# One form of the mixer's inverse by DMA, and a modulation whose GpSimd sums are split for one wide product per feed-forward pass

## What was changed

Modulation in the feed-forward: GpSimd folds into a buffer of its own, so that the load of the next `w_ada` slab waits only for the first of the three sums. It then splits the 256 sums into a high and a low part by four more operations (times 4097, two subtractions, and the rest), and copies a selector `step_pick` that has a column of ones at the place of this step. TensorE does one product of 512 columns (both parts side by side), which adds the sums over partitions into row `step` of bank 7. The two one-column products and the blank product over the gate bank (`long_zeros`) go; the first clear of bank 7 stays. At the end of the second feed-forward VectorE copies the 20 rows out and TensorE turns them into columns with four small products. The four steps in the MLP stay as they were.

Mixer: the block inversion writes through a transposed view, so that only `t_mat` goes to DRAM and back; TensorE makes `tt_mat` from it with eight transposes, and VectorE copies these out of PSUM. The mask product of the first level moves from GpSimd to VectorE, and the clearing of the padding to behind the modulation loop.

```diff
@@ sync engine
             def modulation(step, late=False):
+                if late:
                     sp.wait_ge(*at("ada_free", step))
+                elif not isinstance(step, int) or step:
+                    sp.wait_ge(*at("ada_part", step * 7 - 5))
                 sp.dma_start(ada_raw[:, :, :], rows["w_ada_2"][:, :, bass.ds(step * 256, 256)]).then_inc(S("ada_loaded"), 16)
@@ GpSimd
+            ps_(pool.memset(step_line[:, :], 0.0))
+            ps_.sync()
+            ps_(pool.memset(step_line[:, ADA_EARLY - 1:ADA_EARLY], 1.0))
+            pool.memset(step_line[:, 2 * ADA_EARLY - 1:2 * ADA_EARLY], SPLIT).then_inc(S("pads"), 1)
...
+            def modulation(step, name):
+                flat = ada_raw[:, :, :].rearrange("p k m -> p (k m)")
+                fold, parts = ada_fold[name], ada_parts[name]
+                pool.wait_ge(*at("ada_loaded", step * 16 + 16))
+                pool.tensor_tensor(ada_raw[:, :, :], ada_raw[:, :, :], c_act[:, :].unsqueeze(2).to_broadcast([P, KT, 256]),
+                                   ALU.mult).then_inc(S("ada_part"), 1)
+                pool.wait_ge(*at("ada_part", step * 7 + 1))
+                pool.tensor_tensor(fold[:, :], flat[:, 0:1024], flat[:, 1024:2048], ALU.add).then_inc(S("ada_part"), 1)
+                pool.wait_ge(*at("ada_part", step * 7 + 2))
+                pool.tensor_tensor(fold[:, 0:512], fold[:, 0:512], fold[:, 512:1024], ALU.add).then_inc(S("ada_part"), 1)
+                pool.wait_ge(*at("ada_part", step * 7 + 3))
+                pool.tensor_tensor(fold[:, 0:256], fold[:, 0:256], fold[:, 256:512], ALU.add).then_inc(S("ada_part"), 1)
+                pool.wait_ge(*at("ada_part", step * 7 + 4))
+                pool.tensor_tensor(fold[:, 256:512], fold[:, 0:256], step_line[:, 2 * ADA_EARLY - 1:2 * ADA_EARLY].to_broadcast([P, 256]),
+                                   ALU.mult).then_inc(S("ada_part"), 1)
+                pool.wait_ge(*at("ada_part", step * 7 + 5))
+                pool.tensor_tensor(fold[:, 512:768], fold[:, 256:512], fold[:, 0:256], ALU.subtract).then_inc(S("ada_part"), 1)
+                pool.wait_ge(*at("ada_part", step * 7 + 6))
+                if not isinstance(step, int) or step:
+                    pool.wait_ge(*at("ada_taken", step))
+                pool.tensor_tensor(parts[:, 0, :], fold[:, 256:512], fold[:, 512:768], ALU.subtract).then_inc(S("ada_part"), 1)
+                pool.tensor_copy(step_pick[:, :], step_line[:, bass.ds(step * -1 + (ADA_EARLY - 1), ADA_EARLY)])
+                pool.wait_ge(*at("ada_part", step * 7 + 7))
+                pool.tensor_tensor(parts[:, 1, :], fold[:, 0:256], parts[:, 0, :].bitcast(F32), ALU.subtract)\
+                    .then_inc(S("ada_free"), 1)
...
             with pool.Fori(0, FF_STEPS - 2) as i:
-                modulation(i + 1)
+                modulation(i + 1, "ffn1")
+            pool.wait_ge(*at("ada_taken", FF_STEPS - 1))
+            pool.memset(qkvp[:, :, 0:3], 0.0).then_inc(S("pads"), 1)
...
-                pool.wait_ge(*at("mix_evac", 9))
-                pool.tensor_tensor(tiles(b_mat, UNITS), tiles(lt_mat, UNITS),
-                                   spread(con[:, C["levels"] + (FIRST_LEVEL + 1) * P:C["levels"] + (FIRST_LEVEL + 2) * P], UNITS),
-                                   ALU.mult).then_inc(S("inv_b"), 1)
                 pool.wait_ge(*at("blocks_inverted", 1))
-                pool.dma_start(tt_diagonal, tiles(inverse_blocks, BLOCK)).then_inc(S("blocks_stored"), 16)
-                pool.wait_ge(*at("blocks_inverted", 2))
-                pool.dma_start(t_diagonal, tiles(turned_blocks, BLOCK)).then_inc(S("t_stored"), 16)
+                pool.dma_start(t_diagonal, tiles(inverse_blocks, BLOCK)).then_inc(S("blocks_stored"), 16)
                 pool.wait_ge(*at("conv4_done", 12))
                 pool.wait_ge(*at("blocks_stored", 16))
-                pool.dma_start(tiles(tt_mat, UNITS), tt_whole).then_inc(S("tt_loaded"), 16)
-                pool.wait_ge(*at("t_stored", 16))
                 pool.dma_start(tiles(t_mat, UNITS), t_whole).then_inc(S("t_loaded"), 16)
@@ VectorE
                 dve.wait_ge(*at("ada_taken", ADA_EARLY))
+                dve.tensor_copy(ada_rows, ps[7][0:ADA_EARLY, :]).then_inc(S("ada_rows"), 1)
                 g, r = VECS["b_ada_2"]
                 n = 2 * ADA_EARLY
-                st(dve.tensor_tensor(ada[:, 0:n], ps[7][:, 0:n], vec[:, g * P + r:g * P + r + n], ALU.add))
+                dve.wait_ge(*at("ada_cols", 1))
+                st(dve.tensor_tensor(by_half(ada[:, 0:n]), ps[7][:, 0:n].rearrange("p (m s) -> p m s", m=2),
+                                     by_half(vec[:, g * P + r:g * P + r + n]), ALU.add))
...
-                t = tiles(inverse_blocks, BLOCK)
+                t = tiles(inverse_blocks, BLOCK).rearrange("q b a -> q a b")
...
-                dve.wait_ge(*at("blocks_inverted", 1))
-                dve.tensor_copy(tiles(turned_blocks, BLOCK), t.rearrange("q a b -> q b a")).then_inc(S("blocks_inverted"), 1)
...
             evac(10, mpad[:, 2:4, 2:2 + T])
+            between_halves(con[:, C["levels"] + (FIRST_LEVEL + 1) * P:C["levels"] + (FIRST_LEVEL + 2) * P])
...
             evac(12, cb[:, 2:4, :])
-            dve.wait_ge(*at("tt_loaded", 16))
-            dve.wait_ge(*at("t_loaded", 16))
+            for b in range(2):
+                dve.wait_ge(*at("t_turned", b + 1))
+                dve.tensor_copy(tt_mat[:, b * 512:(b + 1) * 512], ps[2 + b][:, :]).then_inc(S("inv_t"), 1)
@@ TensorE
+            def modulate(step, name):
+                pe.wait_ge(*at("ada_free", step + 1))
+                pe.matmul(ps[7][0:ADA_EARLY, :], step_pick[:, :], ada_parts[name].rearrange("p a t -> p (a t)"), start=False, stop=False, skip_group_check=True)\
+                    .then_inc(S("ada_taken"), 1)
...
+            def turn_rows():
+                pe.wait_ge(*at("ada_rows", 1))
+                for half in range(2):
+                    for part in range(2):
+                        mm = pe.matmul(ps[7][:, half * ADA_EARLY:(half + 1) * ADA_EARLY],
+                                       ada_rows[:, part * T + half * P:part * T + (half + 1) * P], ident[0:ADA_EARLY, 0:ADA_EARLY],
+                                       start=(half == 0 and part == 0), stop=(part == 1), skip_group_check=True)
+                mm.then_inc(S("ada_cols"), 1)
...
                     pe.wait_ge(*at("x_in", 4))
+                    long_zeros(ps[7])
...
                     deep(i * 3 + (s + 2), slab=s + 2, begin=begin)
-                    modulate(i + (0 if name == "ffn1" else FF_STEPS - 1))
-                    pe.wait_ge(*at(name + "_gate", i + 2))
-                    long_zeros(gate_bank)
+                    modulate(i + (0 if name == "ffn1" else FF_STEPS - 1), name)
...
+                    if name == "ffn2" and m == 3:
+                        turn_rows()
...
             square_sums("n2")
-            long_zeros(ps[5])
...
-            pe.wait_ge(*at("tt_loaded", 16))
             pe.wait_ge(*at("t_loaded", 16))
+            for b in range(2):
+                for u in range(4 * b, 4 * b + 4):
+                    mm = pe.transpose(unit(ps[2 + b], u % 4), unit(t_mat, u), ident)
+                mm.then_inc(S("t_turned"), 1)
```

More of the change, by code:

```diff
@@ L62 @@
 ADA_EARLY = ADA_STEPS - ADA_MLP
+SPLIT = 4097.0
 _at = 0
@@ L194 @@
     "scale_rows": (("qk_row", 1), ("short_row", 1), ("o_row", 1)),
-    "block_moves": (("tt_blank", 16), ("lt_stored", 16), ("blocks_loaded", 16), ("blocks_stored", 16), ("tt_loaded", 16)),
-    "t_moves": (("t_blank", 16), ("t_stored", 16), ("t_loaded", 16)),
+    "block_moves": (("t_blank", 16), ("lt_stored", 16), ("blocks_loaded", 16), ("blocks_stored", 16), ("t_loaded", 16)),
     "conv_steps": (("conv_mid", 2), ("conv_done", 1)),
@@ L200 @@
     "sums": (("n1_stat", 1), ("n2_stat", 1), ("qk_stat", 1), ("short_stat", 1), ("o_stat", 1), ("n3_stat", 1),
-             ("g_stat", 1), ("f_stat", 1), ("lat_stat", 1), ("ln_stat", 1), ("y_stat", 1), ("x3_stat", 1), ("z_stat", 1)),
+             ("ada_cols", 1), ("g_stat", 1), ("f_stat", 1), ("lat_stat", 1), ("ln_stat", 1), ("y_stat", 1), ("x3_stat", 1), ("z_stat", 1)),
     "row_banks": (("gate_row", 2), ("z_bank", 4)),
     "row_reads": (("gate_kept", 2), ("z_sq", 4)),
-    "row_steps": (("blocks_inverted", 2), ("mo_half", 1), ("g_add", 3), ("gate_ready", 1), ("z_total", 2)),
+    "row_steps": (("blocks_inverted", 1), ("mo_half", 1), ("ada_rows", 1), ("g_add", 3), ("gate_ready", 1), ("z_total", 2)),
     "roots": (("n1_std", 1), ("n2_std", 1), ("qk_std", 1), ("short_std", 1), ("o_std", 1), ("n3_std", 1),
@@ L305, in two_blocks @@
         raw = sb("raw", [P, SLOTS, SLAB])
+        step_line = sb("step_line", [P, 2 * ADA_EARLY])
+        step_pick = sb("step_pick", [P, ADA_EARLY], F32R)
         wh = sb("wh", [P, SLOTS, SLAB], F32R)
@@ L448, in two_blocks @@
         y_eps, z_eps, scale_m = kr, kr_raw, ps[6][:, T:2 * T]
```

(81 more changed lines are left out.)

## The computation

```python
def swiglu_ffn(x, w_in, w_out):
    gate, up = jnp.split(x @ w_in, 2, axis=-1)
    return (jax.nn.silu(gate) * up) @ w_out

# in the gated delta rule, for every head and chunk
    lower = jnp.where(strict, jnp.einsum('bhncd,bhnsd->bhncs', k_beta, k) * decay, 0.0)
    rhs = jnp.concatenate([v_beta, k_beta * jnp.exp(g)[..., None]], axis=-1)
    sol = lax.linalg.triangular_solve(lower, rhs, left_side=True, lower=True, unit_diagonal=True)

# first block
        h = h + 0.5 * swiglu_ffn(rmsnorm(h, ffn1_norm[layer]), ffn1_w_in[layer], ffn1_w_out[layer])
        ...                                            # the mixer: h = h + mixer(rmsnorm(h))
        h = h + 0.5 * swiglu_ffn(rmsnorm(h, ffn2_norm[layer]), ffn2_w_in[layer], ffn2_w_out[layer])
    return rmsnorm(h, final_norm)

# second block
    c_act = jax.nn.silu(c)
        mod = c_act @ w_ada[l] + b_ada[l]              # 1024 x 6144: "the modulation"
        shift1, scale1, gate1, shift2, scale2, gate2 = [m[:, None, :] for m in jnp.split(mod, 6, axis=-1)]
        h = rms_norm(x, g_pre_mix[l]) * (1.0 + scale1) + shift1
        ...
```

## Baseline

| | before |
|---|---|
| device time, median of 3 | 1004.71 us (1003.38 to 1006.36) |
| profiled execution | 1007.52 us, its span 1005.7 us |
| busy: TensorE, VectorE, GpSimd, ScalarE | 976.8, 785.7, 513.3, 501.5 us |
| granted clock of TensorE | 0.991 of full speed |
| chain that ended last, shares | TensorE 76%, VectorE 12%, GpSimd 4%, issue 3% |
| one feed-forward pass, 78.07 to 95.88 us | 17.81 us: TensorE busy 17.81, VectorE 10.86, GpSimd 10.19, ScalarE 6.80 |
| in the second feed-forward, 414.60 to 432.50 us | 17.90 us: TensorE busy 17.90, VectorE 14.94, GpSimd 12.52, ScalarE 7.64 |
| in its second pass | GpSimd's last sum ends at 405.85 us, the modulation's products come at about 414.3 us |
| mixer, between the twelfth slab's products and the inverse | 302.05 to 303.14 us, 1.09 us of issue in the chain |

### Its profile

How to read it: one execution, slowest core, us unless ns; L and a number is a source line. 1 busy time by engine, 2 the same in 40 slices (tenths; PEclk the granted TensorE clock), 3 DMA queues, 4 the chain that set the end, 5 groups by cost and what they waited for, 6 DMA issues and landing times.

```text
span 1005.7 us, 18801 instructions
## 1 busy us (share of the span) xinstructions
PE 976.8 (97%) x7638; PEld 928.3 (92%) x7638; DVE 785.7 (78%) x808; ACT 501.5 (50%) x587; POOL 513.3 (51%) x306
## 2 busy tenths in 40 slices
PE   8999999999979999999999999999989999999997
PEld 7999999999978899999999999988979979999996
DVE  5666867699986579888687779998978888778764
ACT  7443343377542464433434756667657454343432
POOL 4575757610145027667577699999940104314400
PEclk9999999999989999999999999999989999999999
DMA  8967777745362267686776475572235617676641
GB/s 270 353 236 258 243 231 233 245 128 172 102 181 79 84 215 252 212 273 224 243 248 218 130 206 158 133 224 84 85 106 191 205 47 248 220 251 197 213 163 42
DMA packets 166814, 191.17 MB, mean 190 GB/s; under 512 B 10702, under 2 KB 155676, under 8 KB 166636
## 3 DMA queue, kind: packets, MB, share of 16 engines
q1 hardware_dynamic: 165580, 186.13, 57.2%
q0 software_dynamic: 1008, 4.18, 1.5%
q10 hardware_dynamic: 176, 0.15, 0.1%
HBM read 187.70 MB, written 2.75 MB: 189 GB/s over the span
## 4 chain that ended last, share of the span: by engine, by line
PE 76%; DVE 12%; POOL 4%; issue 3%; ACT 2%; SPq 1%; DMA 1%; ACTq 0%; DVEq 0%; POOLq 0%
PE ps L2095 47%; PE ps L2139 11%; PE ps L2147 9%; DVE wl L1362 3%; POOL work L839 2%; DVE ps L1772 2%; POOL con L836 2%; PE ps L2327 1%; ACT wh L870 1%; PE ps L2378 1%; PE ps L2191 1%; SPq L567 1%; POOL work L832 1%; PE ps L2167 1%; PE ps L2251 1%
## 5 line engine op out<-in xcount | busy, mean ns | idle before, releaser
L2095 PE MATMUL ps<-xh,wh 128*128 128x256 f32 x1208 | 341.6, 283 | 8.0 <-DVE work L1389 5.1
L2095 PE MATMUL ps<-xl,wh 128*128 128x256 f32 x1208 | 337.0, 279 | 0.0
L2095 PE MATMUL ps<-xh,wl 128*128 128x256 f32 x1208 | 336.9, 279 | 0.0
L1367 DVE TENSOR_TENSOR wl<-raw,wh 128x2048 fp32r<-128x2048 f32 x78 | 244.3, 3132 | 64.1 <-ACT wh L876 64.0
L2095 PEld LDWEIGHTS ps<-xh,wh 128*128 128x128 f32 x1208 | 228.2, 189 | 14.4 <-issue 7.0
L2095 PEld LDWEIGHTS ps<-xh,wl 128*128 128x128 f32 x1208 | 229.5, 190 | 0.0
L2095 PEld LDWEIGHTS ps<-xl,wh 128*128 128x128 f32 x1208 | 228.2, 189 | 0.5
L876 ACT ACTIVATE wh<-raw 128x2048 fp32r<-128x2048 f32 x78 | 149.6, 1918 | 143.5 <-PE ps L2095 125.6
L1362 DVE TENSOR_TENSOR wl<-raw,wh 128x2048 fp32r<-128x2048 f32 (+1 forms) x72 | 178.9, 2491 | 30.5 <-ACT wh L870 29.8
L696 POOL TENSOR_TENSOR ada_raw<-ada_raw,c_act 128x2048 f32<-128x2048 f32 x24 | 88.9, 3704 | 206.4 <-DMA ada_raw<-in_w_ada 200.6
L870 ACT ACTIVATE wh<-raw 128x2048 fp32r<-128x2048 f32 (+1 forms) x74 | 139.4, 1888 | 66.2 <-PE ps L2095 50.7
(11 more groups left out here) (428 smaller groups left out, 1749.9 us busy)
## 6 DMA issues: line engine op xcount, KB each, us to landing
raw<-in_ffn_w_in SPq DMA_DIRECT2D x43, 1024.0 KB, 7.4
ada_raw<-in_w_ada SPq DMA_DIRECT2D x24, 1024.0 KB, 5.1
raw<-in_ffn_w_out SPq DMA_DIRECT2D x22, 1024.0 KB, 5.0
raw<-in_w_in SPq DMA_DIRECT2D x18, 1024.0 KB, 5.4
raw<-in_w_mlp_in SPq DMA_DIRECT2D x16, 1024.0 KB, 5.5
raw<-in_w_mlp_out SPq DMA_DIRECT2D x16, 1024.0 KB, 4.9
raw<-in_w_mix_in SPq DMA_DIRECT2D x14, 1024.0 KB, 5.5
raw<-in_w_mix_out SPq DMA_DIRECT2D x4, 1024.0 KB, 7.1
```

Of the source, the lines that this page charges most:

```text
L1367: dve.tensor_tensor(wl[:, s % SLOTS, :], raw[:, s % SLOTS, :], wh[:, s % SLOTS, :].bitcast(F32), ALU.subtract).then_inc(low_done, 1)
L2095: mm = pe.matmul(bank[:, m * T:(m + 1) * T], w[:, k, m * P:(m + 1) * P], r[:, k, :], start=(m == 0 and k == 0 and j == 0), stop=(k == KT - ...
```

## A guess before measuring

The prediction took GpSimd's feed-forward pass, 18.4 us against TensorE's 17.4 us, as the bound. First feed-forward 8 us, second -1, mixer 0 and turn of rows 0.5 were summed as +7 us: 1012 us, range 998 to 1019 us.

## On the chip

The kernel now needs 1.1% more time.

| | before | after |
|---|---|---|
| device time, median of 4 | 1004.80 us (1003.38 to 1006.36) | 1019.16 us (1015.21 to 1021.03) |
| ratio, 95% interval | | 1.0108 (1.0072 to 1.0143) |
| span of the profiled execution | 1005.7 us | 1016.4 us |
| busy: TensorE, VectorE, GpSimd | 976.8, 785.7, 513.3 us | 978.1, 834.5, 621.2 us |
| shares of the chain: TensorE, GpSimd | 76%, 4% | 44%, 29% |

The account below looks back on a forecast made before the run.

Parts of the forecast that it names:

- The main cause: Feed-forward passes: four added GpSimd sums of 256 elements plus VectorE's turns make GpSimd's pass 18.4 us, above TensorE's 17.4 us.
- TensorE's own pass: Feed-forward: one 512-column product (0.25 us) replaces products of 0.34 and 0.32 us; 17.8 to about 17.4 us, 8 us over 20 passes.
- 6.8 us of turns: GpSimd's feed-forward pass: held up by three VectorE subtractions at 1.94 us and two short operations at about 0.5 us.
- 8 us on the first feed-forward: First feed-forward: about 3.5 us of initial delay, then eight passes at 18.4 instead of 17.83 us add 4.6 us.
- -1 us on the second: Second feed-forward: GpSimd's lead is used up halfway, so TensorE's gain and the stall nearly cancel, -1 us.
- the delay of the first added sums: First feed-forward's start: GpSimd has no lead there, so the added sums delay the products by about 3.5 us.
- GpSimd's lead of 8 us: Second feed-forward, second pass: GpSimd is 8 us ahead, a lead used up halfway through the stage.
- a pass before as 17.8 us in both stages: Feed-forward before the change: TensorE sets the end and is busy for all of a pass's 17.8 us.
- The forecast's way to the other side: Feed-forward: VectorE mostly misses GpSimd, which keeps within 17.4 us a pass; 999 us; faster by over 0.3% had chance 0.25.
- The turn of the rows: Turn of the gathered modulation rows: adds 0.5 us.
- The mixer: Mixer: one form fewer by DMA ends a wait, but eight turns and two copies come in; 0 us.
- the wait of 1.09 us: Mixer, before the inverse: one form fewer by DMA should end this 1.09 us wait.

## Review

### Why the prediction was right in its sum and wrong in its stages

**The main cause held.** The forecast was that GpSimd, with four more operations a pass and VectorE's turns between them, would need more than TensorE's own pass, and that the kernel would get slower. Measured 1.0108 (1.0072 to 1.0143), about 11 us more; the forecast was 1012 us, 7 us more (its terms, 8, -1, 0 and 0.5 us, add up to 7.5). By the ratio the changed kernel stands at 1015.7 us; the median of its four runs, 1019.16 us, lies just above the forecast range of 998 to 1019 us. The cause is GpSimd's step, its work on the 256 columns of one pass: it lasts 18.0 us without an idle moment, TensorE's own pass 16.6 us, and TensorE waits for GpSimd in 16 of 20 passes. With the four splitting operations left out the kernel took 0.9871 of the time before and every looped pass from the fourth on was 16.57 us; with two more sums it took 1.0505. The loss is 2.4% between the change with and without its split, 24 us, which 18 passes of 1.45 us (26 us) account for.

**It is the turns.** A turn is the time for which an operation of one engine is held up while one of the other runs. The forecast counted 11.6 us of GpSimd's own work in a step and 6.8 us of turns, 18.4 us. Measured: 18.0 us, of which 11.4 us is its own work, by a step that lost no turn. When one of VectorE's three subtractions in a pass was cut to 16 columns and GpSimd's work left alone, GpSimd's step fell to 14.4 us and the kernel took 0.9885 of the time before. The reading that carried this was cheap: a sum of 256 elements took 0.74 us alone and 2.67 us when a subtraction had started ahead of it.

**TensorE's own pass was mis-sized.** The forecast took the products that go, 0.66 us, off a pass of 17.8 us and put 0.25 us on for the new one: 17.4 us. The new product took 0.23 us, but the 96 products behind it took 10.89 us, where they had taken 11.10 us behind the column products and the blank one. So the gain at the same pace was 0.62 us a pass, 17.19 to 16.57 us, and not 0.4: 12 us in all, none of which the changed kernel kept. The rest of the miss is the pace: 17.8 us was a pass at the slower one.

**The stages came out the other way round.** The forecast put 8 us on the first feed-forward and -1 us on the second; the profiles show +2.3 us up to the end of the first and +6.4 us in the second. Three steps of it did not hold.

First, the delay of the first added sums was taken as 3.5 us. The step itself grew by 5.9 us, from 12.15 to 18.0 us, since one of the added operations lost a turn as well (2.67 us). In the profiled execution it also started 4.7 us earlier (multiplication at 42.61 instead of 47.31 us), though its load was issued no earlier (33.97 against 33.38 us), and only 1.1 us was left. That looks like luck of this execution: TensorE waited 1.2 us here, and in the traces of four variants that hold the whole split it waited 3.2, 4.3, 5.1 and, with two sums more, 5.8 us at the same place.

Second, GpSimd's lead of 8 us in the second feed-forward was to last for half of it. It was gone in one step: the second pass's sums were ready at 405.85 us before, 7.7 us ahead of the products that take them (413.52 us and not the 414.3 us read beforehand), and at 416.01 us after. TensorE waited for GpSimd from there on, eight passes running.

Third, I took a pass before as 17.8 us in both stages. In the second it was 17.19 us: my window of 17.90 us had been laid across passes and not from one step's product to the next. So GpSimd's 18.0 us cost 0.15 us a pass in the first stage and 0.7 us in the second. But the pace belongs to the execution and not to the stage: in the trace of the mixer's part alone, whose feed-forward is that of the kernel before, all nine passes of the second stage took 17.81 us, 160.3 us in all, and the change's 161.2 us would be only 0.9 us more. The changed kernel's pass is GpSimd's 18.0 us at either pace. The errors of the two stages nearly cancelled in the sum, and that the sum came so close is in part luck.

The forecast's way to the other side, GpSimd within 17.4 us a pass, didn't come; its 999 us was also added up wrongly, as 1004.7 - 8 + 3.5 + 0.5 gives 1000.7.

**The turn of the rows** was given 0.5 us for its small products. They lie ahead of VectorE's first residual sum, which waits 1.8 us for them, and the stretch from the last step's product to the next stage's first grew by 1.95 us. Without the turn it was 2.3 us shorter than with it.

**The mixer** was given 0 us. Alone it took 0.9958 (0.9926 to 0.9991), some 4 us less. The cause isn't settled, and the traces don't put the gain into the inverse. TensorE's first products of the inverse, before (start us, us, engine, line):

```profile
303.14 2.02 PE L2327 MATMUL ps<-work 128*128 128x128 f32 x16 [1.09 <-issue]
```

And after, from the eight transposes on:

```profile
299.62 1.04 PE L2421 MATMUL ps<-con,work 128*128 128x128 f32 x8
...
304.06 4.65 PE L2428 MATMUL ps<-work 128*128 128x64 f32 x32 [1.63 <-DVE work L1692]
```

The forecast had the wait of 1.09 us right: it is gone here (with the mixer's part alone TensorE still waited 0.90 us ahead of the transposes). In its place stand the transposes and, inside the inverse, a wait of 1.63 us for VectorE's copies. The window of 305 to 325 us after (PE, PEld, DVE, ACT, POOL busy, granted clock, DMA share, GB/s), where the granted clock was 1.00 before:

```profile
305.00:325.00 20.00, 20.00 (x140) 18.61 (x140) 9.89 (x16) 4.06 (x6) 11.76 (x8) 0.83 0.05 18
```

In this execution TensorE ran part of the inverse at half clock (granted clock 0.50 from 307 to 313 us). From the end of the twelfth slab's products to the first products that use the finished inverse it was 16.9 us before (302.05 to 318.96) and 21.3 us after (299.62 to 320.95). In the trace with the shortened subtraction, which has the same mixer, the clock was 1.00 and this stretch 18.4 us, still 1.5 us longer than before. Where the 4 us come from I can't say: TensorE's two paces alone move a pass by 0.63 us, and the runs of the mixer's part alone spread from 1002.2 to 1017.8 us.

### What to carry to other kernels

Work moved to an engine that is "half idle" must be priced in the pass that it shares, with the turns that it will lose: take the same instruction's shortest and median time from the trace, and add up both engines' SBUF-to-SBUF work against the pass. A pass has to be measured from one marker to the same marker in the next pass, in every stage where the change acts. Compare the stages of more than one execution before putting microseconds on a stage. And a removed instruction can be worth more than its own row: here the products behind it took 0.2 us less.

### What the runs showed of the hardware

TensorE ran its streams of 256-column products at two paces with the granted clock at 1.00: 5.44 or 5.65 us for 48 of them, 0.1133 or 0.1177 us each. A whole stage can run at either (20 passes differ by 12.6 us). In the changed kernel the pace switched several times in each stage; with the split left out the looped passes from the fourth on kept the faster one. What chooses the pace was not tried. The Trainium skill, page "TensorE: Matmul & The Clock Gate", section "Back-to-back issue gap", gives N/2.4 + 2.5 ns for an isolated product, from which 109 ns for 256 columns is my estimate; both paces here lie above it.

A GpSimd copy of 20 columns is not free beside VectorE. The selector's copy after the change (duration ns min/median/max):

```profile
L721 POOL CAST step_pick<-step_line x20: 195/662/2272, 36.7 to 557.5; 128x20 fp32r x19, 128x20 fp32r<-128x20 f32 x1
```

It takes 0.20 us alone and up to 2.27 us when a subtraction of VectorE has started ahead of it.
